# A gated network's inner tile computed turned: the weights' columns stationary, 256 tokens moving

**Trace summary.** The page is one execution under the profiler, slowest core; times in us unless marked ns, Lnnn a source line. Parts: engine busy times, 40 slices in busy tenths (PEclk is TensorE's granted clock), DMA queues, the critical chain, the costliest instruction groups (busy, mean ns, idle before and its releaser), DMA issues.

```text
span 1870.1 us, 24419 instructions
## 1 busy us (share of the span) xinstructions
PE 1849.8 (99%) x9610; PEld 1557.0 (83%) x9610; DVE 1351.5 (72%) x1620; ACT 952.4 (51%) x1416; POOL 122.3 (7%) x177
## 2 busy tenths in 40 slices
PE   8999999999999999999999999999999999999998
PEld 6888888888878887877888888999889988889997
DVE  7898866977879787845589887776575558766554
ACT  5444564544464445544464345654564447555443
POOL 0240001000010000000020001100200001000000
PEclk9999999999999999999999999999999999999999
DMA  9787443877558775554496764544555546226552
GB/s 315 271 279 266 159 154 118 295 251 266 203 204 290 239 257 192 185 181 158 151 327 224 275 221 169 185 168 166 183 180 185 196 161 202 91 90 214 180 184 87
DMA packets 198658, 379.71 MB, mean 203 GB/s; under 512 B 13096, under 2 KB 104752, under 8 KB 198544
## 3 DMA queue, kind: packets, MB, share of 16 engines
q1 hardware_dynamic: 196000, 370.28, 58.2%
q0 software_dynamic: 2208, 7.73, 1.3%
q10 hardware_dynamic: 336, 0.14, 0.0%
HBM read 377.06 MB, written 1.05 MB: 202 GB/s over the span
## 4 chain that ended last, share of the span: by engine, by line
PE 93%; DVE 4%; ACT 1%; issue 1%; DMA 0%; POOL 0%; SPq 0%; DVEq 0%; POOLq 0%; ACTq 0%
PE ps L491 24%; PE ps L493 24%; PE ps L492 24%; PE ps L501 4%; PE ps L1214 4%; PE ps L1217 4%; PE ps L1216 4%; PE ps L686 1%; DVE w_lo L2197 1%; PE ps L636 1%; PE ps L1335 1%; PE ps L1359 1%; DVE h_lat L2245 1%; DVE xt_lo L2214 1%; DMA h_lat<-x_dram 0%
## 5 line engine op out<-in xcount | busy, mean ns | idle before, releaser
L2197 DVE TENSOR_TENSOR w_lo<-raw,w_hi 128x1024 fp32r<-128x1024 f32 x602 | 717.1, 1226 | 166.0 <-ACT w_hi L1486 158.8
L1486 ACT ACTIVATE w_hi<-raw 128x1024 fp32r<-128x1024 f32 x601 | 613.0, 1056 | 241.4 <-PE ps L493 187.4
L491 PE MATMUL ps<-w_hi,xt_hi 128*128 128x512 f32 x1280 | 507.3, 396 | 2.5 <-DVE xt_lo L2355 1.3
L493 PE MATMUL ps<-w_hi,xt_lo 128*128 128x512 f32 x1280 | 497.5, 389 | 0.0
L492 PE MATMUL ps<-w_lo,xt_hi 128*128 128x512 f32 x1280 | 496.5, 388 | 0.0
L491 PE MATMUL ps<-w_hi,ht_hi 128*128 128x512 f32 x784 | 309.9, 395 | 0.0
L493 PE MATMUL ps<-w_hi,ht_lo 128*128 128x512 f32 x784 | 305.6, 390 | 0.0
L492 PE MATMUL ps<-w_lo,ht_hi 128*128 128x512 f32 x784 | 305.4, 390 | 0.0
L491 PEld LDWEIGHTS ps<-w_hi,xt_hi 128*128 128x128 f32 x1280 | 240.6, 188 | 54.4 <-issue 5.2
L493 PEld LDWEIGHTS ps<-w_hi,xt_lo 128*128 128x128 f32 x1280 | 240.3, 188 | 50.6
L492 PEld LDWEIGHTS ps<-w_lo,xt_hi 128*128 128x128 f32 x1280 | 240.7, 188 | 47.8 <-issue 1.2
(11 more groups left out here) (281 smaller groups left out, 1339.4 us busy)
## 6 DMA issues: line engine op xcount, KB each, us to landing
raw<-mlp_w_dram SPq DMA_DIRECT2D x192, 512.0 KB, 4.4
raw<-ffn_w_in_dram SPq DMA_DIRECT2D x174, 512.0 KB, 5.6
arena<-ada_w_dram SPq DMA_DIRECT2D x96, 512.0 KB, 6.0
raw<-ffn_w_out_dram SPq DMA_DIRECT2D x88, 512.0 KB, 4.4
raw<-odd_w_in_dram SPq DMA_DIRECT2D x48, 512.0 KB, 4.8
raw<-attn_w_qkv_dram SPq DMA_DIRECT2D x24, 512.0 KB, 5.0
raw<-even_w_in_dram SPq DMA_DIRECT2D x22, 512.0 KB, 4.6
raw<-ple_w_gate_dram SPq DMA_DIRECT2D x16, 512.0 KB, 4.0
```

Of the source, the lines that this page charges most:

```text
L491: pe.matmul(dst, a_hi, hi, start=start, stop=False)
L493: return pe.matmul(dst, a_lo, hi, start=False, stop=stop)
L1486: act.activation(w_hi[:, slot, c], raw[:, slot, c], ACT.Copy).then_inc(S(f"hi{slot}"), 1)
L2197: TT(w_lo[:, slot, c], raw[:, slot, c], w_hi[:, slot, c].bitcast(F32), ALU.subtract).then_inc(S(f"lo{slot}"), 1)
```

**Starting point.**

| | us |
|---|---|
| timed runs, median of 3 | 1872.02 (1871.77 to 1872.64) |
| profiled execution, its own time | 1872.08 |
| profiled execution, span | 1870.1 |
| TensorE matmuls busy | 1849.8 |
| VectorE busy | 1351.5 |
| ScalarE busy | 952.4 |
| POOL busy | 122.3 |

**Reference program.**

```python
def rmsnorm(x, g):
    y = xf * lax.rsqrt(jnp.mean(xf * xf, axis=-1, keepdims=True) + EPS)
    return y * g

def swiglu(x, w_in, w_out):                 # w_in: 1024 x 5632, w_out: 2816 x 1024
    gate, up = jnp.split(x @ w_in, 2, axis=-1)
    return (jax.nn.silu(gate) * up) @ w_out

h = h + 0.5 * rmsnorm(swiglu(rmsnorm(h, g[0]), ffn1_w_in[i], ffn1_w_out[i]), g[1])
...
h = h + 0.5 * rmsnorm(swiglu(rmsnorm(h, g[4]), ffn2_w_in[i], ffn2_w_out[i]), g[5])
```

**Modification.**

**Products 1 to 10 of each run are turned** (`gated_turned` in place of `up`). The stationary operand is 128 columns of weights, the moving one the 256 tokens of `xt_hi` or `xt_lo`; bank 4 gets the 256 gate columns and bank 5 the 256 up columns, each as two blocks of 128 columns (on partitions) by 256 tokens. Each product has 96 matmuls of 256 columns. The result has hidden columns on partitions, as `w_out`'s product needs it, so `hidden` is gone for steps 1 to 10: ScalarE and VectorE make `ht_hi` and `ht_lo` from `h1` in SBUF. Step 0 stays as it was, with its four transposes.

**The input scale** is now a factor along the free dimension. `first_hidden` turns the two scale columns, broadcast to 128x128, into bank 7; ScalarE copies them to the row `row_scale`. VectorE multiplies the gate half by it (`scaled_gate`), ScalarE applies `Silu` in place, VectorE multiplies by the up half (`gated`). The up half is not scaled any more, in no step: the hidden tile is too large by 1 / `rstd`. The output norm takes that out: POOL keeps D x EPS x (mean square + EPS) in `v_in` and adds it to the sum of squares of the output in place of EPS (`input_scale`, `output_scale`).

**Order.** The wait for `ada_cols` moves from `ada_product` to `first_hidden`. In the last step `scaled_gate`, swish, `gated`, `ht_hi` and `ht_lo` go in two halves of 256; TensorE makes tile 0's two half slabs and the ada product with no transposes between them, then (runs 1 and 3) the transposes of p, and waits for each half of `ht_lo`. ScalarE and VectorE split the next stage's first slab after those halves; before, its first half was split ahead of `ht_low`. The ada sums are counted one by one (`ADA_OPS`), with a fourth place between `scaled_gate` and `gated`.

```diff
 ADA_BATCH = 4
-ADA_PAIRS = ((0, 1, 1), (1, 1, 0), (1, 1, 1), (0, 1, 1)) + ((1, 1, 0),) * 3 + ((0, 2, 1), (1, 1, 0), (1, 1, 1))
-ADA_FIRST = 1
+ADA_OPS = (((0, 2, 1, 1), (1, 2, 0, 1), (2, 2, 1, 1), (0, 2, 1, 1)) + ((1, 2, 0, 1),) * 3
+           + ((0, 3, 1, 1), (1, 2, 1, 1), (2, 3, 1, 0)))
+ADA_FIRST = 2
...
+            def gated_turned(between=None):
+
+                for half in range(2):
+                    if half and between is not None:
+                        between()
+                    slot, uses = ring.take()
+                    for quarter in range(2):
+                        slab(slot, uses, quarter)
+                        for u in range(2):
+                            for t in (2 * quarter, 2 * quarter + 1):
+                                k = 4 * half + t
+                                for b in range(2):
+                                    to = ps[:, 4 + u, b * SEQ:(b + 1) * SEQ]
+                                    c = t * 512 + u * 256 + b * P
+                                    hi, lo = w_hi[:, slot, c:c + P], w_lo[:, slot, c:c + P]
+                                    pe.matmul(to, hi, xt_hi[:, k, :], start=k == 0 and b == 0, stop=False,
+                                              skip_group_check=True)
+                                    pe.matmul(to, hi, xt_lo[:, k, :], start=False, stop=False, skip_group_check=True)
+                                    last = pe.matmul(to, lo, xt_hi[:, k, :], start=False, stop=k == KT - 1,
+                                                     skip_group_check=True)
+                            if k == KT - 1 and u == 0:
+                                last.then_inc(S("f_up0"), 1)
+                        last.then_inc(S(f"used{slot}"), 1)
...
             def ada_product(run, batch):
 
-                if run and batch == 0:
-
-                    pe.wait_ge(S("ada_cols"), run)
                 pe.wait_ge(S("ada_mac"), 48 * run + 16 * (batch + 1))
...
                 def first_hidden():
                     if run == 3:
                         pe.wait_ge(S("gate_set"), 1)
-                    hidden("f_", base, 2)
+                    pe.wait_ge(S("f_h1"), inner_count(run, 0))
+                    for k in range(2):
+                        for m in range(MT):
+                            last = turn(ps[:, 6, k * SEQ + m * P:k * SEQ + (m + 1) * P], h1[:, m, k * P:(k + 1) * P])
+                    last.then_inc(S("f_ht_ps"), 1)
+                    if run:
+                        pe.wait_ge(S("ada_cols"), run)
+                    q = NORM_OF_RUN[run] % 4
+                    pe.wait_ge(S("rstd"), 2 * NORM_OF_RUN[run] + 2)
+                    for m in range(MT):
+                        last = turn(ps[:, 7, m * P:(m + 1) * P], rstd[:, q, m:m + 1].to_broadcast([P, P]))
+                    last.then_inc(S("f_ht_ps"), 1)
...
                 for i in range(FFN_STEPS - 1):
                     if i:
-                        hidden("f_", base + i, 2)
-                    up(4, "f_up0", None if i else first_hidden)
-
-                    pe.wait_ge(S("f_ht"), base + i + 1)
+                        pe.wait_ge(S("f_h1"), inner_count(run, i))
+                    gated_turned(None if i else first_hidden)
+
+                    pe.wait_ge(S("f_ht"), turned_count(run, i))
...
                 tile_rows(0, slot, *ht(j - 1), 0, 0)
-                hidden("f_", base + j, 2)
-                if run % 2:
-                    p_fill(run // 2)
                 slab(slot, uses, 1)
                 tile_rows(0, slot, *ht(j - 1), 0, 1)
                 ada_product(run, 2)
-                pe.wait_ge(S("f_ht"), base + j + 1)
+                if run % 2:
+                    pe.wait_ge(S("f_h1"), inner_count(run, j, 2))
+                    p_fill(run // 2)
                 for k in range(2):
+                    pe.wait_ge(S("f_ht"), turned_count(run, j, k + 1))
                     slab(slot2, uses2, k)
                     last = tile_rows(0, slot2, *ht(j), 0, k, final=k == 1)
                 last.then_inc(S("acc0"), 1)
...
+                def pieces(j):
+                    return ((0, 256), (256, 512)) if j == FFN_STEPS - 1 else ((0, 512),)
+
+                def swish(j):
+                    for p, (c0, c1) in enumerate(pieces(j)):
+                        act.wait_ge(S("f_t"), inner_count(run, j, p + 1) - 2 * (run + 1))
+                        act.activation(sg[:, j % 2, c0:c1], sg[:, j % 2, c0:c1], ACT.Silu).then_inc(S("f_sg"), 1)
+
+                def turned(j):
+                    to = ht_hi[:, 2 * (j % 2):2 * (j % 2) + 2, :].rearrange("p k n -> p (k n)")
+                    if j == 0:
+                        act.wait_ge(S("f_ht_ps"), 2 * run + 2)
+                        act.activation(row_scale[:], ps[:, 7, 0:SEQ], ACT.Copy)
+                        act.activation(to, bank(6), ACT.Copy).then_inc(S("f_ht_hi"), 1)
+                        return
+                    for p, (c0, c1) in enumerate(pieces(j)):
+                        act.wait_ge(S("f_h1"), inner_count(run, j, p + 1))
+                        act.activation(to[:, c0:c1], h1[:, j % 2, c0:c1], ACT.Copy).then_inc(S("f_ht_hi"), 1)
...
-                gated(base, 0)
+                for m in range(MT):
+                    dve.wait_ge(S("f_sg"), inner_count(run, 0) - 1 + m)
+                    TT(h1[:, m, 0:256], ps[:, m, 256:512], sg[:, m, 0:256], ALU.mult).then_inc(S("f_h1"), 1)
+
+                def pieces(j):
+                    return ((0, 256), (256, 512)) if j == FFN_STEPS - 1 else ((0, 512),)
+
+                def scaled_gate(j):
+                    if j == 1:
+                        dve.wait_ge(S("f_ht_hi"), turned_count(run, 0))
+                    dve.wait_ge(S("f_up0"), base + j + 1)
+                    for c0, c1 in pieces(j):
+                        b = (c1 - c0) // SEQ
+                        TT(cut(sg[:, j % 2, c0:c1], b, SEQ), cut(ps[:, 4, c0:c1], b, SEQ), over(row_scale[:], 1, b),
+                           ALU.mult).then_inc(S("f_t"), 1)
+
+                def gated(j):
+                    slot, uses = ring.back(3)
+                    dve.wait_ge(S(f"used{slot}"), 2 * uses)
+                    for p, (c0, c1) in enumerate(pieces(j)):
+                        dve.wait_ge(S("f_sg"), inner_count(run, j, p + 1))
+                        TT(h1[:, j % 2, c0:c1], ps[:, 5, c0:c1], sg[:, j % 2, c0:c1], ALU.mult).then_inc(S("f_h1"), 1)
+
+                def ht_low(j):
+                    hi = ht_hi[:, 2 * (j % 2):2 * (j % 2) + 2, :].rearrange("p k n -> p (k n)")
+                    lo = ht_lo[:, 2 * (j % 2):2 * (j % 2) + 2, :].rearrange("p k n -> p (k n)")
+                    src = bank(6) if j == 0 else h1[:, j % 2, :]
+                    for p, (c0, c1) in enumerate(pieces(j)):
+                        dve.wait_ge(S("f_ht_hi"), turned_count(run, j, p + 1))
+                        TT(lo[:, c0:c1], src[:, c0:c1], hi[:, c0:c1].bitcast(F32), ALU.subtract).then_inc(S("f_ht"), 1)
...
                     ada_sums(second)
                     split()
                     ada_sums(third)
-                    gated(base + i + 1)
+                    scaled_gate(i + 1)
+                    ada_sums(fourth)
+                    gated(i + 1)
...
-                split((0,))
                 ht_low(FFN_STEPS - 1)
-                split((1,))
+                split()
...
+            def input_scale(m):
+
+                k = n["sq"] % 4
+                pool.wait_ge(S("ssq"), 2 * n["sq"] + m + 1)
+                v = v_in[:, m:m + 1]
+                step(pool.tensor_scalar(v, ssq[:, k, m:m + 1], 1.0 / D, EPS, ALU.mult, ALU.add))
+                pool.tensor_tensor(rstd[:, k, m:m + 1], v, minus_half[:, 0:1], ALU.pow).then_inc(S("rstd"), 1)
+                step(pool.tensor_scalar(v, v, D * EPS, None, ALU.mult))
+                n["sq"] += m
+
+            def output_scale():
+
+                for m in range(MT):
+                    k = n["sq"] % 4
+                    pool.wait_ge(S("ssq"), 2 * n["sq"] + m + 1)
+                    r = rstd[:, k, m:m + 1]
+                    step(pool.tensor_scalar(r, ssq[:, k, m:m + 1], v_in[:, m:m + 1], 4.0 / D, ALU.add, ALU.mult))
+                    pool.tensor_tensor(r, r, minus_half[:, 0:1], ALU.pow).then_inc(S("rstd"), 1)
+                    n["sq"] += m
```

More of the change, by code:

```diff
@@ L98, in shape_tables, with inner_count, turned_count @@
     return t, decay, np.ascontiguousarray(pool)
+NORM_OF_RUN = (0, 4, 7, 11)
+def inner_count(run, j, piece=1):
+    last = FFN_STEPS - 1
+    return (FFN_STEPS + 2) * run + (2 + j if j < last else 1 + last + piece)
+def turned_count(run, j, piece=1):
+    last = FFN_STEPS - 1
+    return (FFN_STEPS + 1) * run + (j + 1 if j < last else last + piece)
 class Ring:
@@ L168, in build @@
         rstd_h = sb("rstd_h", [P, 32])
+        row_scale = sb("row_scale", [P, SEQ])
+        v_in = sb("v_in", [P, MT])
         minus_half = sb("minus_half", [P, 32])
@@ L1631, in ffn @@
                 split()
```

(46 more changed lines are left out.)

6 lines of the change are left out of this document (3 added, 3 removed).

**Effect.** The edit hardly moved the run time (+0.45%).

The changed kernel takes 1880.84 us (median of 5 runs, 1879.96 to 1881.48); the kernel before took 1872.14 beside it. The ratio is 1.0045, 95% interval 1.0034 to 1.0056: slower by 0.45%, 8.7 us, against a forecast of 1881.0. The span of the profiled execution grew from 1870.1 to 1879.0 us.

What follows compares the result with a forecast made beforehand. TensorE's own instruction stream was taken to bound the gated networks, with almost no waits. +26.4 - 18.3 + 0.9 = +9.0 us gave a forecast of 1881.0 us, stated range 1878.0 to 1885.5.

Steps and rivals of the forecast that it cites:

- Product turned: Ten products in each of four runs: 96 matmuls of 256 columns replace 48 of 512, 0.66 us each, +26.4 us.
- Transposes: Steps 1 to 10 of each run lose ten groups of four hidden-tile transposes: -18.3 us over four runs.
- Scales as a row: Two more transposes a run in the middle of product 1, 0.11 us each: +0.9 us.
- low bound: 1878.5 us: 4 x 0.2 back if the run's end hides a wait, and dearer transposes behind ada products.
- Output norm and POOL: Input scale gets a third POOL operation, delaying the second tile's scale up to 0.27 us at the start; costed at nothing.
- Steady steps and step 1: VectorE grows 0.5 us a step but fits; 3.8 us left in plain steps, about 1.1 in step 1; no cost.
- End of a run: In each run's last step, helpers are ready about 1.5 us earlier, which buys nothing.
- Rival A: Turned products: columns alone are paid, 113.3 ns per 256-column matmul; -16.2 us, 1855.9; chance 0.05.
- the rule of the Trainium skill: Turned products: columns over 2.4 GHz plus about 2.5 ns a matmul; +0.12 us a product, time near 1861.
- Rival C: No change: needs 2.25 us back in each run, only the run's end could give it; chance 0.03.
- Rival B: VectorE or new hand-overs set the pace: 1 us in each step 1 and four crowded steps, +8, 1889; chance 0.07.
- no load on the path inside a run: SyncE's waits move by an ada sum at most; slabs land 5.6 us after issue, none on the path.

Runs made afterwards that it cites:

- halves alone: The kernel before, with each matmul of 512 columns of products 1 to 10 issued as two of 256, tokens still stationary: 1896.95 us, ratio 1.0133.
- run 3: Not a follow-up kernel: one of the four gated-network runs inside the kernel, counted from 0, the one with pooling sums; it grew most in the changed kernel, by 2.4 us.
- VectorE loaded: The changed kernel with two more multiplies of 128x256 on VectorE ahead of every step's gate scaling, result not used: 1886.51 us.

**Why the prediction was right.**

- **Product turned, +26.4 us.** The step was right, the size 1.6 us too high. 96 matmuls take 11.51 us in the changed kernel as in the earlier trace rows, and halves alone cost 24.8 over 40 products by the spans (1894.9 against 1870.1; 25.0 by the medians). I had added 0.03 a product for the crossing to 512 columns; the halves pay 0.62 a step and the transposes' crossing goes the other way.
- **Transposes, -18.3 us.** Also right in kind and 1.1 us too large. From the halved kernel's span to the changed one's (1879.0) are -15.9 us; with 0.9 for the two new transposes and 0.4 for the wait in run 3 set aside, -17.2, or 0.43 a group instead of 0.46. I took the price of a group between matmuls of 512 columns, while the stream from which they are missing has 256. That is a remainder between two runs, but the steps agree: 17.41 against 16.98 us is 0.43.
- **Scales as a row, +0.9 us.** The eight transposes are there, at 0.21 us for the two of a run, 0.84 in all.
- **The sum.** 24.8 - 17.2 + 0.9 + 0.4 = +8.9, the growth of the span. So the mechanism that I forecast made 8.5 of it. That +9.0 was hit within 0.1 is partly luck: two terms were too large with opposite signs, and a wait that I had not forecast filled the rest. (The low bound of the forecast's own range is also off: 0.8 and 1.4 below 1881.0 are 1878.8, not 1878.5.)
- **Output norm and POOL.** No wait of TensorE names the scales, and the stages between the networks kept their length.
- **Steady steps and step 1.** Forecast: 0.68 for the new multiplies, 15.2 us of VectorE a step, 1.1 us of cover in step 1. Measured: 0.69, 14.9, 1.16.
- **End of a run.** It bought nothing, as said; even in one piece the chain is in time.
- **Rival A** (columns alone are paid) and the rule of the Trainium skill, page "TensorE: Matmul & The Clock Gate" (Back-to-back issue gap), that came near it fall on the 11.51 us of a product. **Rival C** falls with it.
- **Rival B** was not met, but I had judged its distance wrongly. I named the splits queued behind VectorE's new waits and left out ScalarE's queue. Before, the swish waited for TensorE alone; now it waits for VectorE, with the high parts and run 3's pooling tile behind it. There the lead is not 3.8 us: one wait is in the changed kernel already, and a gate scaling 1.2 us later costs 5.8 us, part of it by the clock that falls behind the wait. That cost was in no term of mine. I had also put no load on the path inside a run, by the median of 5.6 us from issue to landing; one slab took 16 in the changed kernel, and with VectorE loaded it was on the path. The forecast held because the table of ada sums keeps one sum behind the scaling in these steps of run 3, not because there was room.

**What to carry to other kernels.**

Turning a product so that its result needs no transposes trades two prices that both stand in a trace of the kernel before: here twice the matmuls, +0.63 us for 48 of 512 columns, against four transposes at 0.44 to 0.47. A gated product makes half as many hidden columns as it computes, so it has only four transposes to save; by the same prices a product whose 512 columns are all hidden would save eight, and the trade would go the other way (this is an estimate from the prices of this case, no run tried it). When a step is moved to another engine, look at what is queued behind the instruction that now waits for it, on every engine of the chain: the cost showed two hand-overs further, in the run where TensorE depends on what stands behind that instruction. And count more than the wait: here one of 2.3 us cost 1.6 more in the product behind it, by the granted clock.

**What was not expected of the hardware.**

- The price of an fp32r matmul is not its columns plus a fixed part below 256 columns: 0.227 us for 512, 0.120 for 256, 0.112 for 128. The run had tokens stationary; that turned products with fewer than 256 tokens moving would fall into the same is likely, since the orientation made no difference at 256, but not shown.
- Four 128x128 transposes cost 0.47 us ahead of matmuls of 512 columns and 0.44 ahead of those of 256, and no row of waits shows either.
- After about 2 us without work on TensorE the granted clock was 0.50 for a while, in two kernels at the same place (waits of 2.3 and 2.0 us); each time the product that followed took 1.6 us longer.
